# Own weight chunks earlier in the weight stream, and attention stepped by ticks, in a hybrid decoder step

## The diff under test

The own blocks get an order of their own (first gates and queries in turn, the pooling inputs later), and BESIDE, the number of own chunks behind each key/value chunk, changes: 32, 32, 24, 0 in the four blocks where it was 16, 32, 22, 18. In the two value blocks each key/value chunk counts as four ticks, every other chunk as one, and norms, turns and attention run by ticks: on the few cores TensorE takes such steps between the four token blocks of a value chunk. The norm of the second keys takes two ticks a unit, a unit of the attention starts every 3.3 ticks (it was 2.5 places), AT_FIRST is 17 ticks behind the second keys (it was 11 places). The gates are kept without the norm's factor, which the sigmoid applies later. The inputs x are loaded a little closer together.

```diff
+KV_TICKS = 4
...
-OWN_STREAM = [(OWN_B, i, j) for i in range(BLOCKS) for j in range(BLOCK_TILES[i] // KC)]
-BESIDE = [2] * KV_CHUNKS + [4] * KV_CHUNKS + [3, 3, 2] * 5 + [0]
+ORDER = [B_GATE, B_Q, B_GATE + 1, B_Q + 1, B_GATE + 2, B_GATE + 3, *range(B_GATE_POOL, B_POOL - 2), B_U, B_U + 1,
+         *range(B_POOL - 2, BLOCKS)]
+OWN_STREAM = [(OWN_B, i, j) for i in ORDER for j in range(BLOCK_TILES[i] // KC)]
+BESIDE = [2, 2, 4, 4, 5, 5, 5, 5] + [4] * KV_CHUNKS + [4, 4, 4, 4, 2, 2, 2, 2] + [0] * KV_CHUNKS
...
+TICKS = [KV_TICKS if chunk[0] == KV and n > K_END else 1 for n, chunk in enumerate(STREAM)]
+TICK = [sum(TICKS[:n]) for n in range(PLACES)]
+END = [TICK[n] + TICKS[n] - 1 for n in range(PLACES)]
...
-pieces = lambda n: [i for i in range(KV_CHUNKS) if 8 * i // 5 == n]
+pieces = lambda n: [i for i in range(KV_CHUNKS) if 7 * i // 5 == n]
...
-BIAS, SIZE, SUM, WEIGH, TURN_W, APPLY = 1, 2, 3, 4, 5, 7
-AT_FIRST = KV_LAST[1] + 11
-APPLY_HALF = [KV_LAST[2] + 4, KV_LAST[3] + 3]
+BIAS, SIZE, SUM, WEIGH, TURN_W, APPLY = 1, 2, 3, 4, 6, 8
+NORM_TICKS = [1, 2]
+AT_FIRST = END[KV_LAST[1]] + 17
+APPLY_HALF = [END[KV_LAST[2]] + 4, END[KV_LAST[3]] + 3]
...
-ROLES = [Role("few", MANY, FEW, TOKENS, True, 2.5, 1, 6, 2, 5, 3), Role("many", 0, MANY, P, False, 3.2, 1, 5, 4, 3, 3)]
+ROLES = [Role("few", MANY, FEW, TOKENS, True, 3.3, 1, 6, 2, 5, 3), Role("many", 0, MANY, P, False, 4.4, 1, 5, 4, 3, 3)]
...
                         if last:
                             mm.then_inc(kv_done, 1)
+                        if s.NB == KV_TICKS and b < s.NB - 1 and TICKS[n] > 1:
+                            steps(TICK[n] + b)
...
-                    scale = mem.rstd[rows, s.NB + 2:s.NB + 3] if i < B_POOL else 1.0
+                    scale = mem.rstd[rows, s.NB + 2:s.NB + 3] if i < B_GATE else 1.0
...
-                    nc.scalar.activation(to[:, cols], x[h * s.ROWS:(h + 1) * s.ROWS, :], ACT.Sigmoid).then_inc(gates_made, 1)
+                    rows = slice(h * s.ROWS, (h + 1) * s.ROWS)
+                    nc.scalar.activation(to[:, cols], x[rows, :], ACT.Sigmoid,
+                                         scale=mem.rstd[rows, s.NB + 2:s.NB + 3]).then_inc(gates_made, 1)
```

More of the change, by code:

```diff
@@ L85 @@
 K_END = STREAM.index((KV, 2, 0)) - 1
+TICKS = [KV_TICKS if chunk[0] == KV and n > K_END else 1 for n, chunk in enumerate(STREAM)]
+TICK = [sum(TICKS[:n]) for n in range(PLACES)]
+END = [TICK[n] + TICKS[n] - 1 for n in range(PLACES)]
+PLACE_OF = [n for n in range(PLACES) for _ in range(TICKS[n])]
 CONST_AT = 3
-pieces = lambda n: [i for i in range(KV_CHUNKS) if 8 * i // 5 == n]
+pieces = lambda n: [i for i in range(KV_CHUNKS) if 7 * i // 5 == n]
 SUMS_AFTER = KV_LAST[0] - 1
-TAKEN = [max(n, KV_LAST[0] + 1) for n in LAST]
-U_TURN_AFTER = [LAST[B_U] + 2, LAST[B_U + 1] + 2]
+TAKEN = [max(n, KV_LAST[0] + 1 + i) if i < B_GATE else n for i, n in enumerate(LAST)]
+assert len(set(TAKEN)) == BLOCKS
+U_TURN_AFTER = [END[LAST[B_U + half]] + 4 for half in range(2)]
 GP = 2
@@ L105 @@
 GROUPS = NPAGE // GP
-BIAS, SIZE, SUM, WEIGH, TURN_W, APPLY = 1, 2, 3, 4, 5, 7
-AT_FIRST = KV_LAST[1] + 11
-APPLY_HALF = [KV_LAST[2] + 4, KV_LAST[3] + 3]
-APPLY_NEW, TURN_S = KV_LAST[3] + 4, KV_LAST[3] + 8
+BIAS, SIZE, SUM, WEIGH, TURN_W, APPLY = 1, 2, 3, 4, 6, 8
+NORM_TICKS = [1, 2]
+AT_FIRST = END[KV_LAST[1]] + 17
+APPLY_HALF = [END[KV_LAST[2]] + 4, END[KV_LAST[3]] + 3]
+APPLY_NEW, TURN_S = END[KV_LAST[3]] + 4, END[KV_LAST[3]] + 8
 GATE_AT = KV_LAST[3] + 9
@@ L159, in __init__ @@
         s.STORED_UNITS = [n for n in range(s.UNITS) if n % s.HALF_UNITS in (0, s.KEYS_S)]
-        s.TURN_AFTER = [KV_LAST[n // s.HALF_UNITS] + 4 + n % s.HALF_UNITS for n in range(s.UNITS)]
+        s.TURN_AFTER = [END[KV_LAST[n // s.HALF_UNITS]] + 4 + n % s.HALF_UNITS * NORM_TICKS[n // s.HALF_UNITS]
+                        for n in range(s.UNITS)]
         s.QW = HD if s.HALVES else s.ROWS
@@ L178, in __init__ @@
         s.APPLY_HALF = [max(APPLY_HALF[0], s.SCORE_AFTER[s.AT[PROMPT, s.HALF_PARTS - 1]] + APPLY), APPLY_HALF[1]]
-        assert s.APPLY_CACHE[-1] < KV_LAST[3] and s.APPLY_HALF[0] < KV_LAST[3] and GATE_AT < FIRST[B_ATTN]
-        s.AT_FREE = TURN_S + 1
-        assert s.TURN_AFTER[-1] < LAST[B_U]
+        assert s.APPLY_CACHE[-1] < END[KV_LAST[3]] and s.APPLY_HALF[0] < END[KV_LAST[3]] and GATE_AT < FIRST[B_ATTN]
+        s.AT_FREE = PLACE_OF[TURN_S] + 1
+        assert s.TURN_AFTER[-1] < min(AT_FIRST, U_TURN_AFTER[0])
         s.ring()
@@ L190, in ring @@
         always = PLACES
-        scored = lambda kind, part: s.SCORE_AFTER[s.AT[kind, part]] + 1
-        turned = lambda kind, part: scored(kind, part) + TURN_W
+        behind = lambda tick: PLACE_OF[tick] + (tick == END[PLACE_OF[tick]] or not s.HALVES)
+        scored = lambda kind, part: behind(s.SCORE_AFTER[s.AT[kind, part]])
+        turned = lambda kind, part: behind(s.SCORE_AFTER[s.AT[kind, part]] + TURN_W)
         keys_used = [scored(PROMPT, s.P_UNITS // 2 * 2 - 1 - n) for n in (2, 0)]
-        values_used = [n + 1 for n in s.APPLY_HALF]
-        pages_used = [scored(CACHE, GROUPS - 1), s.APPLY_CACHE[-1] + 1]
+        values_used = [behind(tick) for tick in s.APPLY_HALF]
+        pages_used = [scored(CACHE, GROUPS - 1), behind(s.APPLY_CACHE[-1])]
+        pooled = PLACE_OF[POOLED_AT]
         s.GP_IN_FROM = LAST[B_GATE_POOL]
-        s.X_OWN_FROM, s.H_FROM, s.PSC_FROM = min(T_AFTER), LAST[B_OUT], KV_LAST[-1] if s.HALVES else KV_LAST[2] + 14
+        s.X_OWN_FROM, s.H_FROM, s.PSC_FROM = min(T_AFTER), LAST[B_OUT], KV_LAST[-1] if s.HALVES else KV_LAST[2]
         base = [(-1, always)] * s.RAW
@@ L209, in ring @@
                 "pages": [(pages_used[0], always)] * 2 + [(pages_used[1], always)] * 2 + [(turned(PROMPT, s.P_UNITS - 1), always)],
-                "pool": [(POOLED_AT, LAST[B_ATTN] - 1), (POOLED_AT, LAST[B_OUT] - 1), (POOLED_AT, always)],
+                "pool": [(pooled, LAST[B_ATTN] - 1), (pooled, LAST[B_OUT] - 1), (pooled, always)],
                 "soft": [(turned(CACHE, GROUPS - 1), always)],
@@ L215, in ring @@
                 "v": [(values_used[0], always)] * 2 + [(values_used[1], always)] * 2,
-                "vs": [(APPLY_NEW + 1, always)],
+                "vs": [(behind(APPLY_NEW), always)],
                 "q": [(scored(PROMPT, s.P_UNITS - 1), always), (LAST[B_POOL - 1], always)],
@@ L225, in ring @@
                 "early": ([(-1, s.PSC_FROM - 1)] * 2 + [(-1, LAST[B_POOL] - 2)] * 2 + [(-1, KV_LAST[-1])] * 2
-                          + [(-1, LAST[B_OUT] - 1)] * 2 + [(-1, TURN_S - 1)]),
+                          + [(-1, LAST[B_OUT] - 1)] * 2 + [(-1, PLACE_OF[TURN_S] - 1)]),
                 "late": [(LAST[B_POOL - 1], always)] * 3 + [(s.AT_FREE, always)] * 3,
@@ L271, in u_rows, with at_step, norm_step @@
         return s.QW if s.kind_of(u) == PROMPT and not s.HALVES else P
-    def at_step(s, n, lag):
-        return [u for u in range(s.AT_UNITS) if s.SCORE_AFTER[u] + lag == n]
+    def at_step(s, tick, lag):
+        return [u for u in range(s.AT_UNITS) if s.SCORE_AFTER[u] + lag == tick]
+    def norm_step(s, tick):
+        units = [(n, END[KV_LAST[n // s.HALF_UNITS]] + n % s.HALF_UNITS * NORM_TICKS[n // s.HALF_UNITS]) for n in range(s.UNITS)]
+        return [n for n, at in units if at == tick], [n for n, at in units if at + NORM_TICKS[n // s.HALF_UNITS] == tick]
     def alike(s, u):
@@ L472, in build @@
         S, S_NEW = ps[:, Z_BANK, 0:2 * P], ps[:, S_BANK, 0:2 * P]
[L473 to L477, removed]
+        ATTN_BANKS = {B_GATE: TURN_BANK, B_Q: OWN_BANK, B_GATE + 1: TURN_BANK, B_Q + 1: Z_BANK}
+        ATTN_BANKS |= {i: OWN_BANK + (n % 2 if FIRST[i] < K_END else 0) for n, i in enumerate(ORDER[4:ORDER.index(B_POOL)])}
+        BANK_OF = [i - B_POOL if B_POOL <= i < B_ATTN else OWN_BANK + i % 2 if i >= B_ATTN else ATTN_BANKS[i]
+                   for i in range(BLOCKS)]
+        BANK_BEFORE = [[BANK_OF[b] for b in ORDER[:ORDER.index(i)]].count(BANK_OF[i]) for i in range(BLOCKS)]
+        LAST_IN_Z = [i for i in ORDER if BANK_OF[i] == Z_BANK and i < B_ATTN][-1]
+        assert LAST[LAST_IN_Z] < PLACE_OF[AT_FIRST]
         const_in, par_in, pages_in = sem("const_in"), sem("par_in"), sem("pages_in")
@@ L495, in build @@
         stored, u_stored, y_stored = sem("stored"), sem("u_stored"), sem("y_stored")
-        bank_free = sems("bank_free", Z_BANK + 1)
+        bank_free = sems("bank_free", TURN_BANK + 1)
         q_zeroed = sem("q_zeroed")
@@ L577, in programs @@
             moved = lambda i: s.HALVES and (B_GATE + 2 <= i < B_U or B_GATE_POOL + 2 <= i < B_POOL)
-            kept_blocks = [i for i in range(BLOCKS) if not B_U <= i < B_GATE_POOL]
+            kept_blocks = sorted((i for i in range(BLOCKS) if not B_U <= i < B_GATE_POOL), key=lambda i: TAKEN[i])
             nat_of = lambda n: s.NAT if n == s.UNITS - 1 else n % s.NAT
@@ L670, in own_chunk @@
                         pe.wait_ge(kv_kept, s.NB * KV_BLOCKS)
-                    if i == B_Q:
+                    if i == ORDER[0]:
```

(100 more changed lines are left out.)

## The computation

```
h = rms_norm(x) @ w_in                       # 2048 -> q, k, v (1024 each), u (1024), g_attn, g_pool (2048 each)
q, k = rms_norm per head of 64
a = stick_breaking(q, [cached k, k], [cached v, v], sb_bias)   # 16 heads: scores, log-sigmoid, scan, exp, times v
b = pool_branch(u)                           # trailing window means (2, 4, 8, 16) minus the token, then w_pool
x = x + (sigmoid(g_attn) * (a @ w_attn_proj) + sigmoid(g_pool) * b) @ w_out
x = x + (silu(gate) * up) @ w_down           # gate, up = rms_norm(x) @ w_gate_up, 5632 wide each
```

## The kernel as it stood

| | us |
|---|---|
| time, median of 3 runs (lowest, highest) | 883.26 (881.22, 886.42) |
| profiled execution's own time | 883.7 |
| its span, core 4 | 881.5 |
| spans of cores 0, 1, 2, 3 | 838.5, 860.7, 879.4, 878.9 |
| spans of cores 5, 6, 7 | 881.2, 879.5, 879.1 |
| TensorE busy, core 4 | 692.6 |
| VectorE, ScalarE, GpSimd busy | 217.1, 197.6, 73.5 |

### Its profile

One profiled execution on the slowest core, in us unless ns is written; L12 is line 12 of the kernel. 1 busy time (PEld: TensorE's weight loads), 2 busy tenths in 40 slices (PEclk: granted clock), 3 DMA queues, 4 the chain that ended last, 5 costly groups with the idle time before them and its releaser, 6 DMA issues.

```text
span 881.5 us, 8356 instructions; the slowest of 8 cores (838.5 to 881.5 us)
## 1 busy us (share of the span) xinstructions
PE 692.6 (79%) x3327; PEld 284.1 (32%) x3327; DVE 217.1 (25%) x326; ACT 197.6 (22%) x328; POOL 73.5 (8%) x82
## 2 busy tenths in 40 slices
PE   3999999989996999888298666667677667676664
PEld 2566555556653555532032111111111111111110
DVE  3823521465637334133021000000000000000000
ACT  4614311455543334241012000110010010000000
POOL 3730000022122120100000000000000000000000
PEclk9999999999997999998699999999999999999998
DMA  8996994548798999999999999999999999999994
GB/s 225 322 317 181 293 266 150 173 138 285 228 281 238 284 333 321 336 296 332 321 327 331 320 338 317 333 322 336 315 339 314 340 317 336 317 340 315 332 327 138
DMA packets 71070, 257.28 MB, mean 292 GB/s; under 512 B 8249, under 2 KB 8377, under 8 KB 70896
## 3 DMA queue, kind: packets, MB, share of 16 engines
q1 hardware_dynamic: 66000, 239.19, 84.8%
q0 software_dynamic: 5024, 17.49, 6.6%
HBM read 255.52 MB, written 1.17 MB: 291 GB/s over the span
## 4 chain that ended last, share of the span: by engine, by line
DMA 52%; PE 35%; DVE 6%; ACT 2%; issue 2%; SPq 1%; POOL 0%; DVEq 0%; ACTq 0%
DMA few_raw<-weights 45%; PE ps L632 18%; PE ps L691 11%; DMA few_vc<-cache_v,few_index_v 3%; DMA few_x_own<-x_own 2%; DMA few_x_raw<-xT 2%; PE ps L659 1%; DVE few_w_lo L1198 1%; PE ps L833 1%; PE ps L760 1%; DVE few_hms L1293 1%; SPq L602 1%; DVE few_nat L1305 1%; PE ps L774 1%; PE ps L790 1%
## 5 line engine op out<-in xcount | busy, mean ns | idle before, releaser
L691 PE MATMUL ps<-few_raw,few_h_x 128*64 128x512 f32 x704 | 189.0, 625 | 79.0 <-DMA few_raw<-weights 77.8
L691 PE MATMUL ps<-few_raw,few_act_x 128*64 128x512 f32 x352 | 96.9, 637 | 43.0 <-DMA few_raw<-weights 42.5
L632 PE MATMUL ps<-few_w_hi,few_xb_hi 128*128 128x512 f32 (+1 forms) x262 | 108.8, 415 | 16.8 <-DVE few_w_lo L1198 16.8
L691 PEld LDWEIGHTS ps<-few_raw,few_h_x 128*64 128x64 f32 x704 | 37.1, 136 | 222.3 <-DMA few_raw<-weights 212.5
L632 PE MATMUL ps<-few_w_hi,few_xb_lo 128*128 128x512 f32 (+1 forms) x262 | 104.0, 397 | 0.0
L632 PE MATMUL ps<-few_w_lo,few_xb_hi 128*128 128x512 f32 (+1 forms) x262 | 103.9, 396 | 0.0
L691 PE MATMUL ps<-few_raw,few_xq 128*64 128x512 f32 x320 | 78.5, 610 | 0.0
L1198 DVE TENSOR_TENSOR few_w_lo<-few_raw,few_w_hi 128x1024 fp32r<-128x1024 f32 x41 | 53.0, 1292 | 60.9 <-ACT few_w_hi L901 60.9
L632 PEld LDWEIGHTS ps<-few_w_hi,few_xb_hi 128*128 128x128 f32 (+1 forms) x262 | 49.0, 187 | 45.6 <-DVE few_w_lo L1198 19.9
L691 PEld LDWEIGHTS ps<-few_raw,few_act_x 128*64 128x64 f32 x352 | 18.6, 138 | 120.5 <-DMA few_raw<-weights 118.3
L901 ACT CAST few_w_hi<-few_raw 128x1024 fp32r<-128x1024 f32 x41 | 42.6, 1040 | 51.1 <-PE ps L659 42.0
(11 more groups left out here) (175 smaller groups left out, 549.9 us busy)
## 6 DMA issues: line engine op xcount, KB each, us to landing
few_raw<-weights SPq DMA_DIRECT2D x444, 512.0 KB, 19.2
few_x_raw<-xT SPq DMA_DIRECT2D x8, 516.0 KB, 14.7
few_psc<-pool_scale SPq DMA_DIRECT2D x1, 512.0 KB, 15.5
few_x_own<-x_own SPq DMA_DIRECT2D x1, 512.0 KB, 21.7
y<-few_y SPq DMA_DIRECT2D x4, 128.0 KB, 12.5
few_const<-const SPq DMA_DIRECT2D x1, 462.5 KB, 12.1
few_kc<-cache_k,few_index_k POOLq DMA_INDIRECT x16
few_vc<-cache_v,few_index_v POOLq DMA_INDIRECT x16
```

What stands on the lines that cost most here:

```text
L632: mm = nc.tensor.matmul(out, x, w[:, k, :], start=start and i == 0, stop=stop and i == 2)
L691: mm = nc.tensor.matmul(bank(i)[k * s.ROWS:(k + 1) * s.ROWS, :], operand(i)[:, at, 0:s.ROWS], raw(n)[:, k, :], start=j == 0, stop=kt >= BL ...
```

## A guess before measuring

The prediction took the time-setting cores as bound by TensorE early and the DMA queue late, the end coming when the last weight lands. It reckoned 883.3 - 13 + 3 = about 873 us, range 861 to 886 us.

## Measured

Run time went up by 1.7%.

The kernel after the change takes 896.41 us (median of four runs, 894.21 to 899.36); the kernel before took 882.36 us beside it. The ratio is 1.0167, with a 95% interval of 1.014 to 1.0194: slower by 1.7%, about 14 us. Some executions of every kernel here are some per cent slower, with the cores of one die at a lower granted clock; what follows leaves them out. The profiled execution took 894.43 us, its slowest core, core 4, spans 892.3 us. TensorE is busy 701.5 us (before 692.6), VectorE 215.8, ScalarE 197.9, GpSimd 71.2.

The account below looks back on a forecast made before the run.

Parts of the forecast that it names:

- A lead of 13 us for the loads: Mostly beside the first keys: 18 own chunks moved ahead of the second values fill about 13 us of DMA idle time.
- Some is given back, 3 us: First values: split pooling chunks and second-key norms crowd VectorE and ScalarE, where TensorE already waited; cost taken as 3 us.
- 16 had been reckoned: At the second values: TensorE arrives some 16 us later, but 18 chunks, 29 us of transfer, are already gone.
- the way to the other side: First values: norms, splits, tighter attention ticks stall TensorE 16 us or more; near 887 us; slower by over 0.5%: chance 0.17.
- about 30 free slots behind the last value chunk: Behind the last value chunk: about 30 slots are free, which the queue should not exhaust before it ends its backlog.

## Review

### Why the prediction was wrong

The forecast was faster, about 873 us, by a sum of 13 us gained and 3 us given back. It came out 14 us slower than the kernel before, outside the range given.

**The main cause.** The change moves 18 own weight chunks out of the second values to earlier places and presses the attention into the first values (13 of its 17 units are scored by their last chunk, where it was 9), beside own chunks in bursts of four. TensorE then ends the last value chunk 22 us later in the mean of cores 2 to 7 (395.7 us instead of 373.4), and only 15 us of that come back behind it (506.5 us to the end became 491.1); the slowest core decides, and its loss is larger than the mean. With the old distribution and the old pace of the attention put back, and the ticks and the later gate factor kept, the kernel took 879.04 us, a ratio of 0.998 to the kernel before. With the new distribution and only the attention begun 12 ticks later the ratio was 1.0055 instead of 1.0167. So the distribution, with the attention as it was placed in it, is the cause; the placing is about two thirds of the loss, and the ticks are none. The order of the own chunks, the closer loads of the inputs x and the result banks were put back together with the distribution and are not told apart from it.

**A lead of 13 us for the loads: right in size, but not as reckoned.** Behind the last value chunk the kernel is done 15 us sooner than before. In the kernels with the new distribution that rest takes 487 to 495 us on each core, whether its value chunks end early or late; had they ended at 373.4 us as before, the cores would by this have ended near 865 us in the mean (an estimate: 373.4 + 491.1). The reckoning went by idle DMA time that is filled. In the keys of core 4 little of it was (32 us became 29), and up to the end of the value chunks the DMA engines stood idle longer, about 86 us instead of 62.

**"Some is given back, 3 us": the step that failed, by its size.** It was 22 us in the mean. On core 4, whose value chunks end 27 us later, 9.4 us are lost in the keys beyond the time of the 16 chunks moved there, and 17.2 us in the values, which take 206.9 us with 24 own chunks where they took 204.0 us with 40. TensorE there reached the second values 51 us later (332.9 us for 282.1), where 16 had been reckoned; a part of that is attention work that was moved ahead of them. In the longest stall a late weight, its split, a scan and the window means stand in line on ScalarE and VectorE ahead of the one score that TensorE waits for, 10.5 us; the longest such wait before was 5.3 us. With the attention begun 12 ticks later this wait was gone, and the values took 12.5 us less. The price of 3 us leaned on the reading that TensorE had already waited 11.40 us for a gather of cached values in the first values. That row was misread: it is the time of the gather itself, it lies in the second values, and TensorE stood idle at most 2.9 us for it. The forecast had named 16 us of such stalls as the way to the other side, at 887 us, and held it unlikely.

**What a stall costs was taken from the wrong place.** The forecast let the end hang on the loads alone, with about 30 free slots behind the last value chunk for their backlog. There the queue did stay full (DMA share 1.00 from 400 to 851 us after). It ran dry ahead of that point. Before, it had a backlog from 310 us on: the share was 1.00 from 300 to 380 us, and a core whose value chunks ended 4.2 us later than another's ended with it. After, the share is 0.77 from 320 to 400 us. A value chunk frees its slots only when TensorE is through it, and no own chunks lie between. So the loads are tied to TensorE up to the last value chunk, and each stall there goes into the end.

**The cores drift apart.** With the loads tied to TensorE, each core's own stalls show. With the first keys' turns (the transposes of their normalized units) and the attention both put later, the mean core was about as fast as before (870 to 875 us in five runs, before 870.1 to 871.1 on that chip), but the cores lay 13.6 to 22.6 us apart instead of 3.4 to 8.8, and the kernel still measured 1.006.

**What stays open.** How much the late weights of the first values add: with nine ring slots instead of six in the kernel after the ratio was 1.0106, with an interval from 1.001 to 1.0202, while six instead of seven in the kernel before cost nothing (0.9996). Putting the first keys' turns two places later took about 4 us of their stall out of the chain of core 4; whether it shows in the time is unclear (1.0156, 1.0081 to 1.0231). Which of the things put back together (distribution, order, loads of x, banks) makes up the last third of the loss was not tried. And why the cores differ so much in their stalls was only seen, not explained.

### What to carry to other kernels

Work moved ahead in a stream is gained only if the engine that consumes it still reaches the next release of buffers on time; read the DMA share of the stretch that the work was taken out of as well, because a stretch that was full with it may run dry without it. A delay that costs nothing while a queue has a backlog (4.2 us between two cores here) is paid in full once the queue is tied to the stalled engine, and then the slowest core counts rather than the mean. A row of a chain that names a transfer gives the time of the transfer, not how long the engine stood idle for it (11.40 us and at most 2.9 us here). Steps hung on places of a stream change their distance in time when the chunks at those places change (0.9 us for an own chunk, 6.3 us for a key chunk): after each reordering, look at who waits at them.

### What the runs showed of the hardware

TensorE's granted clock fell with the stalls and added to them. In these windows of core 4 after (us, busy time of five engines with TensorE first, TensorE clock, DMA share, GB/s) the mean clock is 0.66 of full speed where TensorE was busy 9.53 of 20 us, and full again in the next:

```profile
280.00:300.00 20.00, 9.53 (x46) 5.39 (x46) 10.71 (x31) 4.10 (x8) 2.97 (x4) 0.66 0.41 137
300.00:320.00 20.00, 19.89 (x124) 10.98 (x121) 10.92 (x17) 10.81 (x19) 4.73 (x5) 1.00 0.98 325
```

So part of that window ran at the lower of its two levels, 1.2 instead of 2.4 GHz: the twelve products that start at 292.80 us, right behind the stall, took 4.96 us, where twelve at 348.82 us took 2.79 us. The Trainium skill says in "TensorE: Matmul & The Clock Gate", section "What's actually happening", that the throttled rate is the default and that activity releases it. The trace agrees: the clock was low behind the idle stretch and back at 1.00 in the next window. In the first values the mean clock was 0.96 before and 0.91 after, with the attention 12 ticks later 0.99 (195.7 to 312.0 us).

Up to the end of the last value chunk core 4 has 1881 recorded products before and after. TensorE was busy with them for 338.8 of 372.6 us at a mean clock of 0.99 before, and for 349.7 of 399.4 us at 0.95 after. So of the 27 us by which that end came later, 16 us are TensorE standing idle and 11 us are as many products taking longer.
